# RMS norm roots moved from the inputs of the projections to their sums, in a two-layer decoder step

### What does this kernel compute?

```python
def _rmsnorm(x, g):
    y = x * lax.rsqrt(jnp.mean(x * x, axis=-1, keepdims=True) + NORM_EPS)
    return y * g

def _layer(x, ...):
    h = _rmsnorm(x, norm_attn)
    z = h @ w_in                      # q, k, v, gates of both kinds of attention
    ...                               # gated linear attention, windowed attention with sinks
    x = x + jnp.concatenate([o_gla, o_swa], axis=-1) @ w_o
    h = _rmsnorm(x, norm_ffn)
    return x + (jax.nn.silu(h @ w_gate) * (h @ w_up)) @ w_down
```

### Which lines change?

The split parts are now made from x times the norm's weight, without the root: ACT writes the high part with the weight as its scale, and DVE writes the low part in one scalar_tensor_tensor. The roots multiply the projections' sums instead. DVE takes all projections' sums out of PSUM, and multiplies by the root as it does; for the rotated ones the rotation tables are multiplied once per layer; in the feed-forward part DVE multiplies the gate and the up sums in PSUM, before ACT's Silu and before the product. GpSimd makes no low part of h any more, and copies the roots into a row of x that is free by then. The steps are reordered to suit, x's first stretch is loaded in two halves, and `const` is loaded after the parameters.

```diff
         steps.append(("gu", l, i, j, tt, p))
         f = j // 2
         if j % 2 == 0:
-            steps.append(("silu_g", l, i, f, tt, p))
+            steps += [("gate_n", l, i, f, tt, p), ("silu_g", l, i, f, tt, p)]
         else:
-            steps += [("prod", l, i, f, tt, p), ("hid_hi", l, i, f, tt, p)]
+            steps.append(("up_n", l, i, f, tt, p))
             if tt > 0:
                 steps.append(("hid_lo", l, i, f, tt - 1))
+            steps += [("prod", l, i, f, tt, p), ("hid_hi", l, i, f, tt, p)]
             if tt == NTT - 1:
                 steps.append(("hid_lo", l, i, f, tt))
...
-def normed(n, tt, ks=range(KC)):
-    steps = []
-    for k in ks:
-        steps += [("normed", n, tt, k), ("h_hi", n, tt, k)]
-        if k - 1 in ks:
-            steps.append(("h_lo", n, tt, k - 1))
-    return steps + [("h_lo", n, tt, ks[-1])]
...
-def first_norm():
...
+def scaled(n, tt, ks=range(KC)):
+
+    return [s for k in ks for s in (("h_hi", n, tt, k), ("h_lo", n, tt, k))]
...
+    last = n == 2 * DEPTH
     for g in range(KC):
-        steps += down(0, g) + [("square", n, 0, g)]
+        steps += down(0, g) + ([] if last else [("h_hi", n, 0, g)]) + squares(n, 0, [g])
+        if not last and g > 0:
+            steps.append(("h_lo", n, 0, g - 1))
...
-    steps += down(2, 3) + down(2, 4) + step(n, 0, [0, 1]) + down(2, 5) + down(2, 6) + step(n, 0, [2, 3])
...
+    if last:
...
+    else:
+        for g in range(KC):
+            steps += down(2, g)
...
     steps = []
-    for k in range(4, KC):
-        steps += normed(n, 0, [k]) + [("square", n, 2, k - 4)]
-    steps += [("tree", n, 2, 0)] + [("square", n, 2, k) for k in range(4, KC)] + [("tree", n, 2, 1)]
-    steps += z(0, 0) + [("stat", n, 2), ("rstd", n, 2)] + z(1, 0) + z(2, 0)
-    steps += normed(n, 1) + z(0, 1) + z(1, 1) + z(2, 1) + take(0, 0) + take(1, 0)
-    steps += normed(n, 2) + z(0, 2) + take(2, 0) + take(0, 1) + z(1, 2) + take(1, 1) + take(2, 1)
-    steps += z(2, 2) + take(0, 2) + take(1, 2) + take(2, 2) + [("park", l)]
+    if l == 0:
+        steps += scaled(n, 0) + squares(n, 0) + trees(n, 0)
+    steps += z(0, 0) + z(1, 0) + [("stat", n, 0)] + scaled(n, 1) + [("rstd", n, 0)] + squares(n, 1) + trees(n, 1)
+    steps += take(0, 0) + take(1, 0) + project(2, 0)
+    steps += z(0, 1) + z(1, 1) + [("stat", n, 1)] + scaled(n, 2) + [("park", l), ("rstd", n, 1)] + squares(n, 2)
+    steps += trees(n, 2) + take(0, 1) + take(1, 1) + project(2, 1)
+    steps += z(0, 2) + z(1, 2) + [("stat", n, 2), ("rstd", n, 2)] + take(0, 2) + take(1, 2) + project(2, 2)
+    steps += [("scale_rope", l, tt) for tt in range(NTT)]
...
+        if u == U_SQ:
+            steps.append(("caches", l))
...
-    steps += z(u, 0) + [("square", n, NTT - 1, k - 1)] + take(u, 0) + [("square", n, 0, k)]
-    steps += z(u, 1) + [("stat", n, 0), ("rstd", n, 0)] + take(u, 1) + [("square", n, 1, k)]
-    steps += z(u, 2) + normed(n, 0, range(4)) + [("stat", n, 1), ("rstd", n, 1)] + take(u, 2)
-    steps += [("square", n, 2, k)] + normed(n, 0, range(4, KC))
-    steps += part("gu")[:1] + [("stat", n, 2), ("rstd", n, 2)] + normed(n, 1) + normed(n, 2)
-    steps += [("h_settled", n)] + part("gu")[1:] + [s for s in gu if s[0] != "gu"]
+    steps += z(u, 0) + squares(n, NTT - 1, [k - 1]) + take(u, 0) + scaled(n, 0) + squares(n, 0, [k])
+    steps += z(u, 1) + take(u, 1) + scaled(n, 1) + squares(n, 1, [k])
+    steps += z(u, 2) + take(u, 2) + scaled(n, 2) + squares(n, 2, [k])
+    for tt in range(NTT):
+        steps += part("gu")[tt:tt + 1] + [("stat", n, tt), ("rstd", n, tt)]
+    steps += part("gu")[NTT:] + [s for s in gu if s[0] != "gu"]
...
-    steps = first_norm()
+    steps = []
...
+        turns, count, at, ring = [0] * 8, [0] * DEPTH, [0] * DEPTH, [FIRST] * DEPTH
...
-            elif s[0] == "widen":
+            elif s[0] == "widen" or s[0] == "scale_rope" and s[2] == 0:
...
-                    sp.dma_start(x[:, :, cols(0)], x_t[:, :, cols(0)]).then_inc(x_in[0], 16)
+                    sp.dma_start(x[:, 0:4, cols(0)], x_t[:, 0:4, cols(0)]).then_inc(x_in[0], 16)
                     load(l, 0)
+                    sp.dma_start(x[:, 4:KC, cols(0)], x_t[:, 4:KC, cols(0)]).then_inc(x_in[1], 16)
                     load(l, 1)
-                    sp.dma_start(x[:, :, cols(1)], x_t[:, :, cols(1)]).then_inc(x_in[1], 16)
-                    sp.dma_start(x[:, :, cols(2)], x_t[:, :, cols(2)]).then_inc(x_in[2], 16)
                     load(l, 2)
+                    sp.dma_start(x[:, :, cols(1)], x_t[:, :, cols(1)]).then_inc(x_in[2], 16)
+                    sp.dma_start(x[:, :, cols(2)], x_t[:, :, cols(2)]).then_inc(x_in[3], 16)
...
+                    sp.wait_ge(up_scaled, HIDDEN * l)
...
-            def lows(n, tt):
-                m = NTT * n + tt
-                for k in POOL_LOWS:
-                    pool.wait_ge(hi_made, KC * m + k + 1)
-                    nc.gpsimd.tensor_tensor(h_lo[:, k, cols(tt)], tmp_n[:, k % 4, 0:width(tt)],
-                                            h_hi[:, k, cols(tt)].bitcast(f32),
-                                            ALU.subtract).then_inc(h_pool, 1)
...
-                    if u == 1:
-                        lows(2 * l, 0)
...
+                    if u == U_SQ + 1:
+
+                        pool.wait_ge(parked, 16 * (l + 1))
+                        pool.wait_ge(rstd_ready, NTT * (2 * l + 1))
+                        nc.gpsimd.tensor_scalar(x[:, KC - 1, :], rstds[:], 1.0, 0.0, ALU.mult, ALU.add)\
+                          .then_inc(kept, 1)
...
-                ff_full(act, l, i, p)
+                act.wait_ge(gate_scaled, i * (2 * NTT) + (HIDDEN * l + gate_order(i).index((f, tt)) + 1))
...
-            act.dma_start(const[:], consts).then_inc(set_up, 16)
             for l in range(DEPTH):
                 act.dma_start(par[:, NPARAM * l:NPARAM * (l + 1)], params[l]).then_inc(par_loaded, 16)
+            act.dma_start(const[:], consts).then_inc(set_up, 16)
...
+                    dst = (ff_rstds if n % 2 else rstds)[:, cols(tt)]
+                    nc.scalar.activation(dst, bank(stat)[:, 0:w], ACT.Ln, bias=c_("eps"),
                                          scale=1.0 / D_MODEL).then_inc(free(stat), 1)
                     left(act, stat)
-                    nc.scalar.activation(rstds[:, tt, 0:w], rstds[:, tt, 0:w], ACT.Exp,
-                                         scale=-0.5).then_inc(rstd_ready, 1)
+                    nc.scalar.activation(dst, dst, ACT.Exp, scale=-0.5).then_inc(rstd_ready, 1)
...
-                    if n % 2:
+                    if n == 0:
+                        act.wait_ge(par_loaded, 16 * DEPTH)
+                        act.wait_ge(x_in[k // 4 if tt == 0 else tt + 1], 16)
+                    elif n % 2:
                         act.wait_ge(acc_full[n // 2], GROUPS.number["z", n // 2, U_FF - 1, tt] + 1)
-                    elif n > 0:
+                        left(act, ("z", n // 2, U_WO + k, tt))
+                    else:
                         ff_full(act, n // 2 - 1, FPAIRS - 1, 3 * NTT + tt)
-                    act.wait_ge(hf_made, KC * m + k + 1)
-                    nc.scalar.activation(h_hi[:, k, cols(tt)], tmp_n[:, k % 4, 0:width(tt)],
-                                         ACT.Copy).then_inc(hi_made, 1)
+                        ff_left(act, n // 2 - 1, FPAIRS - 1, down_place(k // 4, tt, k % 4, True))
+                    nc.scalar.activation(h_hi[:, k, cols(tt)], x[:, k, cols(tt)], ACT.Copy,
+                                         scale=p_(n // 2, "g_ffn" if n % 2 else "g_attn", k)).then_inc(hi_made, 1)
...
+                    split_in(act, NTT * 2 * l + NTT - 1, KC - 1)
+                    act.dma_start(park, x[:, GH:KC, :]).then_inc(parked, 16)
...
+                    act.wait_ge(kept, l + 1)
+                    left(act, ("z", l, U_SV, NTT - 1))
+                    act.wait_ge(roped, 5 * NTT * l + 1)
...
-                elif s[0] == "take":
-                    _, l, u, tt = s
...
-                    if u == U_SV or U_GV <= u < U_GG:
-                        full(act, z)
...
-                        nc.scalar.activation(tmp_a[:, n_done % 2, 0:w], b[:, 0:w], ACT.Copy)\
-                          .then_inc(free(z), 1)
...
+            def scale_hidden(l, i, tt, p, scaled_sem):
+
+                if isinstance(i, int) and i == 0:
+                    dve.wait_ge(rstd_ready, NTT * (2 * l + 1) + tt + 1)
+                ff_full(dve, l, i, p)
+                b = ff_bank(p)[:, 0:width(tt)]
+                nc.vector.tensor_tensor(b, b, ff_rstds[:, cols(tt)], ALU.mult).then_inc(scaled_sem, 1)
...
-                elif s[0] == "normed":
+                elif s[0] == "h_lo":
                     _, n, tt, k = s
-                    m = NTT * n + tt
-                    w = width(tt)
-                    dve.wait_ge(rstd_ready, m + 1)
-                    dve.wait_ge(par_loaded, 16 * DEPTH)
-                    if KC * m + k >= 4:
```

(188 more changed lines are left out.)

14 lines of the change are left out of this document (1 added, 13 removed).

### What did one profiled run look like?

The page is one execution under the profiler, slowest core; times in us unless marked ns, Lnnn a source line. Parts: engine busy times, 40 slices in busy tenths (PEclk is TensorE's granted clock), DMA queues, the critical chain, the costliest instruction groups (busy, mean ns, idle before and its releaser), DMA issues.

```text
span 2612.4 us, 38388 instructions
## 1 busy us (share of the span) xinstructions
PE 2473.4 (95%) x15298; PEld 2369.5 (91%) x15298; DVE 1095.0 (42%) x2085; ACT 546.3 (21%) x1261; POOL 729.0 (28%) x600
## 2 busy tenths in 40 slices
PE   4999899979999999999989998998999999999997
PEld 4977788979999999999989778797999999999997
DVE  6457685342222222222266566655322222222225
ACT  3026444120000000000230563432100000000002
POOL 4221112333332332333332111123333323323331
PEclk9989899989999999999989999999999999999999
DMA  3300101111111111111122001021111111111112
GB/s 121 122 28 25 33 17 68 43 47 49 41 48 48 40 48 47 42 48 41 49 85 89 18 25 33 19 75 49 41 49 41 47 48 40 48 47 42 48 41 82
DMA packets 47217, 128.73 MB, mean 49 GB/s; under 512 B 4272, under 2 KB 21872, under 8 KB 46320
## 3 DMA queue, kind: packets, MB, share of 16 engines
q1 hardware_dynamic: 37760, 110.51, 13.0%
q10 hardware_dynamic: 9360, 16.88, 1.8%
HBM read 116.04 MB, written 13.37 MB: 50 GB/s over the span
## 4 chain that ended last, share of the span: by engine, by line
PE 86%; DVE 8%; ACT 2%; issue 2%; POOL 1%; DMA 1%; DVEq 0%; ACTq 0%
PE acc L757 14%; PE acc L758 14%; PE acc L759 14%; PE pair_a L757 8%; PE pair_a L758 8%; PE pair_a L759 8%; PE single L757 3%; PE single L759 3%; PE single L758 3%; PE single L930 1%; PE pair_a L874 1%; PE pair_b L907 1%; PE pair_b L757 1%; PE pair_b L759 1%; PE pair_b L758 1%
## 5 line engine op out<-in xcount | busy, mean ns | idle before, releaser
L757 PE MATMUL acc<-h_hi,w_hi 128*128 128x384 f32 (+1 forms) x1872 | 628.5, 336 | 38.0 <-POOL w_lo L700 20.1
L758 PE MATMUL acc<-h_lo,w_hi 128*128 128x384 f32 (+1 forms) x1872 | 614.2, 328 | 0.0
L759 PE MATMUL acc<-h_hi,w_lo 128*128 128x384 f32 (+1 forms) x1872 | 612.7, 327 | 0.0
L696 POOL TENSOR_TENSOR w_hi<-w_raw,const 128x32 fp32r<-128x32 f32 x186 | 52.7, 283 | 1708.8 <-DMA w_raw<-units 1708.8
L700 POOL TENSOR_TENSOR w_lo<-w_raw,w_hi 128x1024 fp32r<-128x1024 f32 x186 | 449.2, 2415 | 15.5
L757 PEld LDWEIGHTS acc<-h_hi,w_hi 128*128 128x128 f32 x1872 | 359.8, 192 | 58.5 <-POOL w_lo L700 20.8
L1408 DVE TENSOR_TENSOR tmp_a<-silu_g,pair_a 128x384 f32<-128x384 f32 x86 | 47.7, 554 | 780.4 <-PE pair_a L759 780.4
L758 PEld LDWEIGHTS acc<-h_lo,w_hi 128*128 128x128 f32 x1872 | 360.0, 192 | 1.0 <-issue 0.3
L759 PEld LDWEIGHTS acc<-h_hi,w_lo 128*128 128x128 f32 x1872 | 359.0, 192 | 0.0
L757 PE MATMUL pair_a<-h_hi,w_hi 128*128 128x384 f32 (+1 forms) x896 | 302.3, 337 | 2.9 <-POOL w_lo L700 2.9
L758 PE MATMUL pair_a<-h_lo,w_hi 128*128 128x384 f32 (+1 forms) x896 | 299.9, 335 | 0.0
(11 more groups left out here) (241 smaller groups left out, 4010.4 us busy)
## 6 DMA issues: line engine op xcount, KB each, us to landing
w_raw<-units SPq DMA_DIRECT2D x186, 512.0 KB, 3.5
park<-x ACTq DMA_DIRECT2D x2, 2112.0 KB, 16.2
x<-park ACTq DMA_DIRECT2D x2, 2112.0 KB, 8.7
x<-x_t SPq DMA_DIRECT2D x2, 1536.0 KB, 9.8
y_t<-x SPq DMA_DIRECT2D x4, 768.0 KB, 3.5
rope<-tables SPq DMA_DIRECT2D x2, 1056.0 KB, 8.9
s<-state_in ACTq DMA_DIRECT2D x4, 512.0 KB, 4.5
state_s<-s SPq DMA_DIRECT2D x2, 1024.0 KB, 7.1
```

The costliest lines, as they stand in the source:

```text
L696: nc.gpsimd.tensor_tensor(w_hi[s][:, 0:SUB], w_raw[s][:, 0:SUB], c_("ones")[:, 0:SUB], ALU.mult)
L757: nc.tensor.matmul(out, wh, hi, start=first, stop=False)
L758: nc.tensor.matmul(out, wh, lo, start=False, stop=False)
L759: return nc.tensor.matmul(out, wl, hi, start=False, stop=last)
```

### How long did it take before?

| | |
|---|---|
| median of 3 runs | 2615.79 us (2613.98 to 2616.58) |
| profiled execution, its span | 2614.52 us, 2612.4 us |
| TensorE matmul busy | 2473.4 us, 95% of the span, mean granted clock 0.971 |
| DVE, ACT, POOL busy | 1095.0, 546.3, 729.0 us |
| chain of work that ended last | PE 86%, DVE 8%, ACT 2%, issue 2% |
| GpSimd, split of one weight unit (L696, L697, L700), mean | 283 + 1048 + 2415 ns |
| DVE add of 128x384 from PSUM (L1422, x264), mean | 536 ns |

### What happened to the run time?

Change in run time: -2.5%.

The changed kernel takes 2551.88 us (median of four executions, 2546.42 to 2552.95) against 2615.43 us: ratio 0.9754, 95% interval 0.974 to 0.9767. The profiled execution spans 2551.1 us instead of 2612.4 us.

A forecast was written before the change was run, and what follows sets the result against it. TensorE, busy 95% of the span, sets the end, so its standstills around a norm count. 27 + 27 + 11 - 12 = 53 us less: 2,562 us predicted, between 2,546 and 2,584 us.

The forecast's parts named there:

- The start: Start of the kernel: first projection at about 11 us instead of 32.07, second at about 17 instead of 46.66; 27 us saved.
- The feed-forward starts: At each feed-forward start, TensorE's waits of 10.1 us (weight split) and 3.5 us (low parts) go: 27 us in two layers.
- The passage between the layers: Between the layers TensorE idles 8 us in 20, half of that stretch at clock 0.50: 11 us saved.
- The cost on DVE: Linear-attention stage: 84 sums moved from ACT to DVE, about 0.54 us each; of their 45 us, 12 on the path.
- The strongest way to a slower kernel: Feed-forward loop: banks come free too late, 264 scalings (141 us) land on the path: 2,692 us; slower given 0.05.

### Why was the prediction right?

The forecast was 53 us less, 2,562 us; measured are 2551.88 us, 63.6 us less (61.2 us in the two traces). The mechanism holds, and most of what was missing is one term that was sized too small.

**The main cause.** TensorE, 95% busy before, stood still wherever the chain of squares, sum, root and scaled input had to be finished before the first projection of a norm, and it now starts from inputs that need no root. TensorE's waits in the first 60 us (total us, times, longest): those for sums of squares before, and then the only one after:

```profile
PE pair_b L800 <- DVE sqb L1438: 30.9, 3, 16.7
```

```profile
PE acc L753 <- POOL w_lo L709: 12.7, 1, 12.7
```

With the sum and root alone put back ahead of each first projection, and all else as changed, the kernel took 2600.49 us, 48.6 us more than the changed kernel: 14.6 at the start, 16.3 and 13.1 at the two feed-forward starts. This shows that waiting for the root is dear, but 48.6 us is no share of the 63.6: that run waited in the new order of steps, in which squares and roots come late. At the first feed-forward start ACT turned to a finished sum only some 5 us later.

**The start: 27 us forecast, 25.4 measured.** The first projection starts at 12.75 us instead of 32.07 us, and TensorE has no other wait in the first 60 us. I had let the loads land at 6 us and the split of the first weight unit take 3.7 us, and had put the start at 11 us, which is more than the two add up to. The split began at 8.28 us, when the constants had landed, and took 4.4 us. As forecast, the first projection ran in part at the slower pace: a matmul every 0.32 us until 17.4 us and every 0.18 us from there, though the granted clock of that window reads 1.00. The new order of the loads is hardly a part of it: with the old order the first projection started 1.2 us later and the kernel took 2553.32 us.

**The feed-forward starts: 27 us forecast, 34.6 measured from the first gate matmul to the next iteration.** This is the term of the sum that was mis-sized. I counted the waits, 10.1 and 3.5 us per layer, and left out what follows them. At the first of these starts TensorE worked 5.19 us at granted clock 0.50 after the 10.1 us, and 3.29 us after the longest of the shorter waits, 3.0 us; by estimate this costs 2.6 and 1.6 us. Waits and clock together are 17.8 us, where 17.3 were measured per layer. With the waits gone the stretch runs at 1.00.

I had also put the 10.1 us down to the low parts that stood ahead of a weight split on GpSimd. Their place in the queue is the smaller part of it. In the trace of before each of the six took 1.0 to 1.4 us, and GpSimd stood idle for 1.6 to 5.7 us ahead of it, until a high part came that is made behind the root. Taking the low parts off GpSimd in the kernel before gained 8.5 and 9.8 us at the two starts (2599.50 us in all). Putting three of eight back into the changed kernel, as zeros of the same size, cost only 2.7 and 2.5 us there (2560.94 us in all). So it was the waiting for the root's chain that held the weight split.

**The passage between the layers: 11 us forecast, 10.8 measured** from layer 1's first projection to its fourth unit. TensorE is busy 20 of 20 us at full clock there, where it had been idle for 8 and granted 0.50 for half. Its waits there before, 1290 to 1345 us:

```profile
PE pair_b L800 <- DVE sqb L1438: 4.9, 2, 3.9
PE acc L757 <- POOL h_lo L715: 2.8, 3, 1.8
PE acc L757 <- DVE h_lo L1467: 1.3, 2, 0.8
```

The wait for the root itself is little of it: with sum and root put back ahead of the projections this way took 40.08 us, 1.7 us more than in the changed kernel (38.39) and 9.2 us less than before (49.24). The rows point to the low parts, which no longer come behind the root, and to the squares' new place in the order; no run separates the two.

**The cost on DVE: 12 us forecast, 9.6 measured** over both layers, of which 4.7 and 4.4 us lie between the fourth projection unit and the first gate matmul. That the size came near is in part luck, for DVE is not shown to be the cause. With the output gates' sums given back to ACT, without the root, this way was 3.3 and 2.5 us shorter, in one execution; with only the loads' order changed, and the same code there, it was 0.9 us longer and 2.0 us shorter. And 1.6 us per layer of the loss is a stretch of the same matmuls that took 20.6 us at granted clock 0.83 before and 22.2 us at 0.77 after. In other runs it took the longer time with these sums on ACT and the shorter one with them on DVE. What sets that clock stays open.

**The strongest way to a slower kernel,** that PSUM banks in the feed-forward loop come free too late, did not happen: nine iterations took 69.71 us each before and after, with 6 us more on DVE in 70 us and TensorE busy throughout. (The forecast of 2,562 us with these 141 us on top is 2,703 us; the 2,692 us given leaves out the 12 us that the sum itself had for DVE.)

### What carries over to other kernels?

A factor that belongs to a token commutes with a product over channels: applied to the sum, it leaves the path of the first matmuls and may be ready a whole projection later. Price such a change by the pauses of the busiest engine, each with the stretch at lower clock behind it, and look through every queue that waits for the chain: here a weight split, which had nothing to do with the norm, stood behind operations that did. Work moved to another engine is free only where that engine has room: 264 scalings cost nothing in the feed-forward loop, where DVE was busy 18 of 70 us. What 84 sums cost in the attention, where it was busy 25 of 30 us in places, is not shown: of the 9.6 us lost, 3.2 are a lower clock in one stretch of each layer. A gain of 2 or 3 us in one execution proves little here: the same code moved by as much as 2 us between runs.

### What did the runs show of the hardware that was not expected?

In these runs a DVE operation with two inputs in SBUF waits for GpSimd, and for a whole instruction. Eight low parts of 128x384 in a row take 4.31 us, 0.54 us each, while GpSimd is idle; one that ran beside a weight split took 2.71 us, and ended at 13.11 us, 0.42 us after GpSimd's subtraction did (12.69 us). Two more beside such subtractions took 2.72 and 2.75 us and ended 0.42 and 0.41 us after them. The changed kernel, two rows of DVE and one of GpSimd:

```profile
10.40 2.71 DVE L1434 SCALAR_TENSOR_TENSOR h_lo<-x,par,h_hi 128x384 fp32r<-128x384 f32 x1
...
500.45 4.31 DVE L1434 SCALAR_TENSOR_TENSOR h_lo<-x,par,h_hi 128x384 fp32r<-128x384 f32 x8
```

```profile
10.16 2.53 POOL L709 TENSOR_TENSOR w_lo<-w_raw,w_hi 128x1024 fp32r<-128x1024 f32 x1
```

With the roots put back first, the eight low parts of the first stretch, beside the first weight splits, took 10.01 us, which is part of why the sum of squares reached TensorE only at 23.97 us there. The Trainium skill, "SBUF — State Buffer", section "Who interferes with whom", says that a DVE instruction with two SBUF inputs contends with a GpSimd instruction that reads SBUF; these rows agree.
